# Modulation weights of the first stage loaded by pairs of tiles, with half of X turned among the products

### What does this kernel compute?

```python
D_MODEL = 1024; SEQ = 512
c_act = jax.nn.silu(c)
h = layer_norm(x)
for l in range(DEPTH):
    ada = (c_act @ w_ada[l] + b_ada[l])[:, None, :]
    sh1, sc1, g1, sh2, sc2, g2 = jnp.split(ada, 6, axis=-1)
    u = h * (1.0 + sc1) + sh1
    y = mixer(u, w_in[l], ...)      # z = u @ w_in, then the branches
```

### What does the change do?

A unit now holds the shifts and the scales of the same two tiles (256 columns of each), and the units are loaded one by one between the chunks of weights. A unit is loaded by eight transfers of 256 KB instead of four of 512 KB. Only unit 0 and the turns of tiles 0 to 3 come ahead of the first products; the other units' rows and columns, and the turns of tiles 4 to 7, stand among them. VectorE adds the bias of unit kt/2 ahead of tiles 0, 2, 4 and 6, and ScalarE's copies are put in another order.

```diff
+    def add_first_bias(v, i):
+        v.wait_ge(*on("pe", "adr", i))
+        o = ps(("adr", i))
+        for j in range(2):
+            v.tt(ad(0, j, 2 * i, 2), o[:, 2 * j:2 * j + 2], vec("b_ada", 0, 8 * j + 2 * i, 2), ALU.add, *([("ad", i)] if j else []))
...
         def first(i):
             for c in range(4):
-                src = A["w_ada"][0][256 * c:256 * c + 256, 512 * FIRST[i]:512 * FIRST[i] + 512]
-                s.dma(W0[i][:, 2 * c:2 * c + 2, :], src.rearrange("(t p) n -> p t n", p=128), f"u{i}{c}", "all")
+                for j in range(2):
+                    src = A["w_ada"][0][256 * c:256 * c + 256, 1024 * j + 256 * i:1024 * j + 256 * i + 256]
+                    s.dma(W0[i][:, 2 * c:2 * c + 2, 256 * j:256 * j + 256], src.rearrange("(t p) n -> p t n", p=128),
+                          f"u{i}{c}", "all")
 
         first(0)
-        first(1)
         for i in range(len(chunks)):
-            if i in (3, 4):
-                first(i - 1)
+            if i in (3, 4, 7):
+                first({3: 1, 4: 2, 7: 3}[i])
...
-    FIRST = (2, 0, 3, 1)
+    FIRST = (0, 1, 2, 3)
...   # pe_start
-        for i in range(2):
-            pe_first_rows(p, i, (0, 1))
+        pe_first_rows(p, 0, (0, 1))
         for kt in range(3):
-            turned(kt)
-        for i in range(2):
-            pe_first_columns(p, i)
-        for kt in range(3, NT):
-            turned(kt)
+            pe_x_turned(p, kt, (4, 5, 6))
+        pe_first_columns(p, 0)
+        pe_x_turned(p, 3, (4, 5, 6))
...   # dve_start
         for kt in range(NT + 1):
-            if kt in (0, 4):
-                for i in (0, 1) if kt == 0 else (3,):
-                    add_bias(v, FIRST[i])
+            if kt % 2 == 0 and kt < NT:
+                add_first_bias(v, kt // 2)
                 v.wait_ge(*v.prior())
-                v.ts(S1[:, kt:kt + 4], ad(0, 1, kt, 4), 1.0, None, ALU.add, None)
+                v.ts(S1[:, kt:kt + 2], ad(0, 1, kt, 2), 1.0, None, ALU.add, None)
...
                 v.ts(sq[kt % 2][:, :], H[:, kt, :], S1[:, kt:kt + 1], ad(0, 0, kt, 1), ALU.mult, ALU.add, ("s", "n0", kt))
-            if kt and kt != 4:
+            if kt:
                 dve_lo(v, "n0", kt - 1, sq)
-            if kt == 3:
-                add_bias(v, FIRST[2])
-                dve_lo(v, "n0", 3, sq)
...   # act_start
         act_first_rows(a, 0)
-        act_first_rows(a, 1)
...
         act_split(a, lin_end["V", 0, 0, "c", 1])
-        for kt in range(4, NT):
-            turned(kt)
         rounded(1)
+        act_first_rows(a, 1)
+        turned(4)
         act_split(a, lin_end["V", 0, 0, "c", 1] + 1)
+        rounded(2)
+        turned(5)
+        rounded(3)
+        turned(6)
         act_first_rows(a, 2)
-        rounded(2)
-        rounded(3)
-        act_split(a, lin_end["V", 0, 0, "c", 2] - 1)
-        act_first_rows(a, 3)
+        turned(7)
+        act_split(a, lin_end["V", 0, 0, "c", 2] + 1)
         rounded(4)
         act_split(a, lin_end["V", 0, 0, "c", 3])
         rounded(5)
+        act_first_rows(a, 3)
         act_split(a, lin_end["V", 0, 0, "c", 3] + 1)
...   # pe_first, in the loop over tiles k = 2 * c + kt, behind the products of V
+                if kt == 0 and c < 3:
+                    pe_first_rows(p, 1 + c, ADA)
...   # and behind the products of the two q/k tiles
-                if k in (0, 1):
-                    if k:
-                        pe_first_columns(p, 2)
-                    pe_first_rows(p, 2 + k, ADA)
-                elif k == 2:
-                    pe_first_columns(p, 3)
+                if k < 4:
+                    pe_x_turned(p, 4 + k, (4,))
+                if kt == 0 and c < 3:
+                    pe_first_columns(p, 1 + c)
```

More of the change, by code:

```diff
@@ L623, in act_first_rows, with pe_x_turned @@
         a.cp(AR[i % 2][:, :], ps(("adw", i))[:, :], ("ar", i))
+    def pe_x_turned(p, kt, group):
+        o = bank(p, group, ("xt", kt), ("act", ("xh", kt)))
+        p.wait_ge(*on("dve", "xn", 3))
+        for b in range(4):
+            p.tr(o[:, b * 128:(b + 1) * 128], X0[:, b, kt * 128:(kt + 1) * 128], ident, *([("xt", kt)] if b == 3 else []))
     def pe_start(p):
@@ L629, in pe_start @@
         p.tr(o[:, 0:128], rows[:, 0, :], ident, "vt0")
[L631 to L636, removed]
-        for i in range(2):
-            pe_first_rows(p, i, (0, 1))
-        for kt in range(3):
-            turned(kt)
-        for i in range(2):
-            pe_first_columns(p, i)
-        for kt in range(3, NT):
-            turned(kt)
+        pe_first_rows(p, 0, (0, 1))
+        for kt in range(3):
+            pe_x_turned(p, kt, (4, 5, 6))
+        pe_first_columns(p, 0)
+        pe_x_turned(p, 3, (4, 5, 6))
     def dve_start(v):
```

### What did one profiled run look like?

One profiled execution on the slowest core, in us unless ns is written; L12 is line 12 of the kernel. 1 busy time (PEld: TensorE's weight loads), 2 busy tenths in 40 slices (PEclk: granted clock), 3 DMA queues, 4 the chain that ended last, 5 costly groups with the idle time before them and its releaser, 6 DMA issues.

```text
span 3408.9 us, 38964 instructions
## 1 busy us (share of the span) xinstructions
PE 3351.4 (98%) x15810; PEld 2695.8 (79%) x15810; DVE 1489.3 (44%) x2376; ACT 1373.9 (40%) x2344; POOL 1360.4 (40%) x703
## 2 busy tenths in 40 slices
PE   7999999999999999999999999999999999999999
PEld 5887778878888788777887888876778887778887
DVE  3436753254332333674426333556555402543320
ACT  3545464234232444455324322254542324742221
POOL 2333434544443433343444444433344443144443
PEclk9999999999999999999999999999999999999999
DMA  6334222545554334421343655421145433123332
GB/s 228 105 112 131 69 56 82 147 142 151 166 162 121 99 105 125 123 63 54 109 141 112 180 168 154 128 77 50 50 143 165 138 97 98 38 71 103 96 93 71
DMA packets 566993, 385.31 MB, mean 113 GB/s; under 512 B 13606, under 2 KB 504310, under 8 KB 566814
## 3 DMA queue, kind: packets, MB, share of 16 engines
q1 hardware_dynamic: 564574, 379.58, 38.0%
q10 hardware_dynamic: 2240, 3.25, 0.4%
HBM read 379.27 MB, written 2.10 MB: 112 GB/s over the span
## 4 chain that ended last, share of the span: by engine, by line
PE 93%; DVE 3%; ACT 2%; POOL 1%; DMA 0%; issue 0%; SPq 0%; DVEq 0%; ACTq 0%; POOLq 0%
PE ps L179 91%; PE ps L183 2%; DVE H L154 0%; DVE NUM L146 0%; ACT UF L138 0%; DMA W<-in_w_ada 0%; ACT whi L142 0%; SPq L176 0%; DVE G L163 0%; ACT ox L138 0%; POOL wlo L146 0%; POOL UL L146 0%; ACT UH L142 0%; DVE mq L154 0%; DVE sp L154 0%
## 5 line engine op out<-in xcount | busy, mean ns | idle before, releaser
L146 POOL TENSOR_TENSOR wlo<-raw,whi 128x1024 fp32r<-128x1024 f32 (+1 forms) x540 | 1257.2, 2337 | 1849.4 <-ACT whi L142 1773.7
L179 PE MATMUL ps<-UH,whi 128*128 128x512 f32 x2656 | 1053.1, 397 | 11.6 <-ACT UH L138 5.8
L179 PE MATMUL ps<-UL,whi 128*128 128x512 f32 x2656 | 1034.9, 391 | 4.0 <-POOL UL L146 3.2
L179 PE MATMUL ps<-UH,wlo 128*128 128x512 f32 x2656 | 1035.8, 390 | 0.0
L142 ACT ACTIVATE whi<-raw 128x1024 fp32r<-128x1024 f32 (+1 forms) x540 | 548.5, 1026 | 747.4 <-PE ps L179 357.4
L179 PEld LDWEIGHTS ps<-UH,whi 128*128 128x128 f32 x2656 | 499.4, 188 | 134.3 <-ACT UH L138 11.5
L179 PEld LDWEIGHTS ps<-UL,whi 128*128 128x128 f32 x2656 | 498.6, 188 | 114.4 <-POOL UL L146 6.5
L179 PEld LDWEIGHTS ps<-UH,wlo 128*128 128x128 f32 x2656 | 499.7, 188 | 107.1 <-POOL wlo L146 2.7
L179 PE MATMUL ps<-GH,whi 128*128 128x512 f32 x704 | 275.3, 391 | 0.0
L179 PE MATMUL ps<-GL,whi 128*128 128x512 f32 x704 | 274.2, 390 | 0.0
L179 PE MATMUL ps<-GH,wlo 128*128 128x512 f32 x704 | 274.0, 389 | 0.0
(11 more groups left out here) (357 smaller groups left out, 4056.4 us busy)
## 6 DMA issues: line engine op xcount, KB each, us to landing
raw<-in_w_in SPq DMA_DIRECT2D x168, 512.0 KB, 3.9
raw<-in_w SPq DMA_DIRECT2D x120, 512.0 KB, 5.2
raw<-in_ada_w SPq DMA_DIRECT2D x96, 512.0 KB, 4.9
raw<-in_w_ada SPq DMA_DIRECT2D x80, 512.0 KB, 4.7
raw<-in_ffn_w_gate SPq DMA_DIRECT2D x44, 512.0 KB, 3.9
raw<-in_ffn_w_up SPq DMA_DIRECT2D x44, 512.0 KB, 3.9
raw<-in_ffn_w_down SPq DMA_DIRECT2D x32, 512.0 KB, 3.9
raw<-in_ev_w_in SPq DMA_DIRECT2D x20, 512.0 KB, 3.7
```

The costliest lines, as they stand in the source:

```text
L146: return self.e.tensor_tensor(o, a, b, op).then_inc(*self.done(*keys))
L179: m = self.e.matmul(o, l, r, start=start, stop=stop)
```

### How fast was the old version?

| what | value |
|---|---|
| time, median of 3 runs | 3412.27 us (3409.8 to 3416.86) |
| time of the profiled execution | 3410.74 us |
| its span | 3408.9 us |
| TensorE (PE) busy | 3351.4 us, 98% |
| VectorE (DVE) busy | 1489.3 us, 44% |
| ScalarE (ACT) busy | 1373.9 us, 40% |
| GpSimd (POOL) busy | 1360.4 us, 40% |
| PE busy in the first 1/40 of the span | 70 to 80% |

### What happened to the run time?

| what | before | changed |
|---|---|---|
| time, median of 4 runs | 3411.03 us (3409.0 to 3416.86) | 3431.08 us (3427.99 to 3434.56) |
| time of the profiled execution | 3410.74 us | 3434.56 us |
| its span | 3408.9 us | 3432.8 us |

The account below looks back on a forecast made before the run. TensorE, busy 98% of the span, was taken to bound the kernel behind the first products. The terms -8 + 5 + 7 + 4 + 1 - 1 = +8 took 3412.3 to 3420.3 us; predicted 3420, range 3411 to 3428.

Parts of the forecast that it names:

- start of the products: Before the first products: 5.4 us of piece feeding and some 2 us of ScalarE copies go, start 8 us earlier.
- moved work less old waits: Among the first products: row products, columns and four turned tiles add about 5 us on TensorE; about 1 us of old waits goes.
- UL behind the bias, three gaps: After tiles 0, 2 and 4: TensorE stands through VectorE's chain, about 2.1 us three times, 7 us in all with GpSimd's interference.
- tile 4 behind the copy of tile 7: Ahead of tile 4: ScalarE's copy (0.6), weight rounding (1.05) and GpSimd's subtraction (2.35) hold it up, 4 us.
- columns of unit 2: Ahead of the columns of unit 2: TensorE waits 1.2 us for two copies.
- low clock behind the waits: Behind the new gaps: after a granted clock of 0.55 seen behind an empty TensorE stretch, perhaps a microsecond more.
- waits hidden by TensorE's queue: First products: queue and later data hide most new waits, about 3410 us; chances 0.07 faster, 0.35 within 0.2%.

### Why was the prediction wrong?

The direction was right: slower was the likeliest case. The size was not: 3420 us and at most 3428 were forecast, and the kernel took 3431.08. The waits were foreseen at their places, and too small; the slow clock behind them was all but left out.

**The main cause of the measured outcome** is the order of work on VectorE and ScalarE, and not the loads. TensorE stood in gaps ahead of tiles 1, 3, 4 and 5 and ahead of one set of columns, 16.55 us in all, and its clock was at half behind the four, and behind the wait ahead of its first product, which cost about 9.3 us in slow products. With UL (the rest of the split activations, which VectorE makes) of tiles 1, 3 and 5 moved ahead of the next bias on VectorE, and the rounding of tile 4 moved ahead of a copy on ScalarE, and nothing else, the kernel took 3411.64 us instead of 3431.08, 0.9993 of the kernel before (3413.07 us beside it) instead of 1.0058.

The account from the first product to the turn behind the stage, forecast against the traces:

| term | forecast | measured |
|---|---|---|
| start of the products | -8 | -6.2 (27.25 against 33.46) |
| moved work less old waits | +5 - 1 | +4.6 (what is left of the stage) |
| UL behind the bias, three gaps | +7 | +9.4 (4.05 + 1.91 + 3.44) |
| tile 4 behind the copy of tile 7 | +4 | +6.0 (5.97) |
| columns of unit 2 | +1 | +1.2 (1.18) |
| low clock behind the waits | "may cost a microsecond more", not in the sum | about +9.3 |
| wait behind the stage | none | -4.4 |
| sum | +8 | +19.9 (103.50 against 83.65) |

- **The step that failed: "the new gaps may cost a microsecond more".** The forecast saw a clock of 0.55 behind an empty stretch of before and priced it once, for all gaps together, and even that microsecond is missing from its sum, whose one +1 is the wait ahead of the columns. The runs showed about 9.3 us in its place. The low clock comes behind each of the four gaps: the pitch, the distance between starts of products, is 0.43 instead of 0.23 us for 3.4 to 5.3 us. Filling the four gaps with spare products gave back 7.6 us on the products of tiles 1, 3, 4 and 5; 0.2 was still lost in tile 3 there. The first tile lost about 1.5 more (12 products in 4.40 us instead of 2.91), after a wait of 3.77 us; no run filled that one. The Trainium skill, "TensorE: Matmul & The Clock Gate", Part 1 on the clock gate, says that the low clock is the default and that activity releases it. The trace agrees: 0.50 at the end of the 5.97 us gap, 1.00 there once it was filled.
- **The gaps were mis-sized, 12 forecast and 16.55 measured.** Every gap was found at its place, from the diff and the order of the programs. The three chains on VectorE measured 9.4 us together; the forecast's own figures, three times 2.1 us and 2.2 for one modulation held up, give 8.5, and it put 7. For tile 4 it had the wrong end of the wait: it named GpSimd's subtraction, which ended at 68.09, the 4 us forecast. TensorE went on only after VectorE's UL of tile 4, at 69.91. UEL (the same rest for 128 of the positions) and UL took 1.83 and 1.75 us there instead of 0.29 and 0.68, beside three subtractions of GpSimd in a row (5.29 us), and the gap became 5.97 instead of 4.
- **The start was 1.8 us late.** The two terms of that step, 5.4 and some 2 us, are 7.4; it put 8. And 2 MB less did not buy 5.4 us. The copy of the last rows needed for the start begins at 20.74 instead of 24.99, 4.25 us earlier: the DMA moved 349 to 353 GB/s from 16 to 20 us, against 391 to 395 before. That the pieces of half the row length are the reason was not tried alone. TensorE too was slower there: the row products of this first unit took 1.06 us each (median) instead of 0.62, although the windows list the clock as 1.00, and the last four, behind the last piece, 1.58 us instead of 1.08. Why is open.
- **Not foreseen: 4.4 us saved behind the stage.** Before, TensorE stood 2.66 us for ScalarE's copy of the V rows after tile 7 and then ran its next products at a clock of 0.55. The next product takes banks 0 and 1 in turn. With one set of rows fewer drawn from that pair, its turn is now bank 1, which VectorE empties, and TensorE goes straight on at 97.89. This is read from the bank order and the trace; no run changed it alone.
- **The rival of the forecast, waits hidden by TensorE's queue, about 3410 us,** did not come: the waits stand whole in the trace, 16.55 us. That 3410 us is close to the kernel with both orders mended (3411.64) is chance, for there the waits were taken away and not hidden.

### What carries over to other kernels?

When work is moved among the products of the bounding engine, read the program order of every helper engine at each new wait: an operation that is ready must not stand behind one that waits for later work of the bounding engine. Price each gap twice, once as waiting and once as products at half clock behind it (here 1.6 to 2.4 us behind each of the four), and add what a busy neighbour does to short operations in the chain. A busy share near 100% does not show a slow clock; the distance between starts does.

### What did the runs show of the hardware?

- Short operations of VectorE beside a subtraction on GpSimd ended with it. In the changed kernel the scale of 128 x 2 elements, 0.17 us alone, took 1.50 us at 23.23 and 1.38 us at 79.78; both ended within 0.03 us of a GpSimd subtraction (22.36 + 2.35 and 78.80 + 2.34). With only ScalarE's order changed, a GpSimd subtraction moved to 55.68, beside the scale at 56.06: that scale took 1.98 us instead of 0.17 and ended within 0.02 us of it. The Trainium skill, "SBUF — State Buffer", "Who interferes with whom", says that a VectorE instruction with two SBUF inputs contends with a GpSimd instruction that reads SBUF; and that in the modes that use two ports, which tensor_scalar can enter, whichever issues first holds the ports that the two engines share for its whole instruction, while the other blocks. The trace agrees: GpSimd's subtraction had started first each time, and the bias additions, which read one input from PSUM, were not held up beside it (two in 0.23 us at 22.97).
- The clock did not fall behind every wait. The same 1.18 us for AR, with the same eight products of 128 x 1 behind it, left it at 1.00 in the kernel with both orders mended and in the one with VectorE's order alone. In the one with spare products it stood at 1.00 for another microsecond and then fell to 0.50, while TensorE was at work. What made the difference, no run shows.
